# Sums of weight blocks: made in DRAM ahead of the feed-forward stage instead of in SBUF within it

## The diff under test

The sums s1 to s4 of all down blocks are made in a DRAM tensor of 8 MB, in 64 transfers of 512 KB that GpSimd issues: a copy or an accumulate of half a quarter's blocks each. One is issued behind each of the 24 conv tiles, nine in each of the four delta-rule groups, and four behind the last one. In batches of alternating parity, GpSimd waits for the batch before the last to have landed. The feed-forward stage then loads a sum like any other block, in order, into a ring of eight half-size buffers. The accumulating loads in that stage and the buffer of s3 are gone. The sums of features are made later: in each feature pair only the first sum is made at once, and the other three behind the first weight copies or, for the first pair of the next quarter, inside the down blocks; TensorE waits for each part of the features by itself.

```diff
+def sum_plan():
+
+
+    stages = (("copy1", "copy3"), ("add1", "add3"), ("copy2",), ("add2",), ("copy4",), ("add4",))
+    plan = [(j + 2 * n, kind, j) for n, kinds in enumerate(stages) for j in range(8) for kind in kinds]
+    return sorted(plan, key=lambda step: step[0])
+
+
+SUMS = sum_plan()
+
+
+def sums_before(batch, parity):
+
+    return sum(b < batch and b % 2 == parity for b, _, _ in SUMS)
...
-    w_s3 = sb("w_s3", [P, 4, P], at=r_ds + 25984)
...
+    w_sums = nc.dram_tensor("w_sums", [4, 4, P, 4, 4, P], F32, kind="Internal").ap()
...
+        if name[0] == "s":
+            return w_sums[int(name[1]) - 1, q, :, i]
...
+    def raw_block(k):
+
+        _, _, width, at = ITEMS[k]
+        v = w_raw.rearrange("p s (h k) c -> p (s h) k c", h=2)
+        return w_raw[:, at // 2 % RAW, :, :] if width == 2 else v[:, at % (2 * RAW)]
+
+    def landed(k):
+
+        h = ITEMS[k][3] % (2 * RAW)
+        return half_full[h], ADA_IN + 16 * sum(at % (2 * RAW) == h for _, _, _, at in ITEMS[2:k + 1])
...
+    def parts_before(j, blk):
+
+
+        return 3 * j + {3: 1, 0: 1, 2: 2, 1: 2, 4: 3, 5: 3, 6: 3}[blk] + (j == 15 and blk > 4)
...
+        for k in range(2, len(ITEMS)):
+            p, name, width, at = ITEMS[k]
+            if at < 2 * RAW:
+                sp.wait_ge(S["w_lo_done"], N_FF - RAW + (at + width) // 2)
             else:
-                sp.wait_ge(S["w_lo_done"], split_items(p - 2, "a" if PAIRS[p - 2][0] == "up" else "w12"))
-            sp.dma_start(w_raw[:, 2 * (p % 2), :, :], w_block(p, "w1")).then_inc(first_full[p % 2], 16)
-
-        def load_second(p):
-            if PAIRS[p][0] == "up":
-                if p == 1:
-                    sp.wait_ge(S["w_lo_done"], N_FF)
-                else:
-                    sp.wait_ge(S["w_lo_done"], split_items(p - 2, "b" if PAIRS[p - 2][0] == "up" else "w22"))
-                sp.dma_start(w_raw[:, 2 * (p % 2) + 1, :, :], w_block(p, "b", 1)).then_inc(second_full[p % 2], 16)
-                return
-            sp.wait_ge(S["w_lo_done"], split_items(p - 2, "b" if PAIRS[p - 2][0] == "up" else "s4"))
-            sp.dma_start(raw_block(p, "s1"), w_block(p, "w21")).then_inc(sum_full[p % 2], 16)
-            if PAIRS[p - 2][0] == "down":
-                sp.wait_ge(S["w_lo_done"], split_items(p - 2, "w22"))
-            sp.dma_start(raw_block(p, "w22"), w_block(p, "w22")).then_inc(second_full[p % 2], 16)
-
-        def load_s3(p):
-            if p > DOWN[0]:
-                sp.wait_ge(S["w_lo_done"], split_items(DOWN[DOWN.index(p) - 1], "s3"))
-            sp.dma_start(w_s3[:, :, :], w_block(p, "w21")).then_inc(s3_full, 16)
-
-        for p in range(1, len(PAIRS)):
-            load_first(p)
-            if PAIRS[p - 1][0] == "down":
-                load_s3(p - 1)
-            load_second(p)
-        load_s3(len(PAIRS) - 1)
+                last = max(m for m in range(len(ITEMS)) if ITEMS[m][3] < at + width - 2 * RAW)
+                sp.wait_ge(S["w_lo_done"], N_FF + last + 1)
+            if name[0] == "s":
+                for batch in (2 * PAIRS[p][1] + 10, 2 * PAIRS[p][1] + 11):
+                    sp.wait_ge(sums_made[batch % 2], 16 * sums_before(batch + 1, batch % 2))
+            sp.dma_start(raw_block(k), w_block(p, name)).then_inc(landed(k)[0], 16)
...
+        def weight_sums(first, last):
+
+            for n in range(first, last):
+                batch, kind, j = SUMS[n]
+                if n == 0 or SUMS[n - 1][0] != batch:
+                    if batch > 1:
+                        pool.wait_ge(sums_made[batch % 2], 16 * sums_before(batch, batch % 2))
+                q, m = j // 2, slice(j % 2 * 2, j % 2 * 2 + 2)
+                out = w_sums[int(kind[-1]) - 1, q, :, :, m]
+                if kind in ("copy2", "copy4"):
+                    source = w_sums[0 if kind == "copy2" else 1, q, :, :, m]
+                    pool.dma_start(out, source).then_inc(sums_made[batch % 2], 16)
+                    continue
+                odd, second = {"copy1": (0, 1), "add1": (1, 1), "copy3": (0, 0), "add3": (0, 1),
+                               "add2": (0, 0), "add4": (1, 0)}[kind]
+                v = w_ff2.rearrange("(k e p) (i t c) -> e t p i k c", e=2, p=P, t=2, c=P)
+                source = v[odd, second, :, :, 4 * q + m.start:4 * q + m.stop]
+                pool.dma_start(out, source, **({"accum_op": ALU.add} if kind[:3] == "add" else {}))\
+                    .then_inc(sums_made[batch % 2], 16)
...
+                weight_sums(2 * i + b, 2 * i + b + 1)
+
+        for i in range(NQKV // 2):
...
             pads(2 * g + 1)
+            weight_sums(NQKV + 9 * g, NQKV + 9 * g + 6)
             tails_of(2 * g + 1)
+            weight_sums(NQKV + 9 * g + 6, NQKV + 9 * g + 9)
...
+        weight_sums(NQKV + 36, len(SUMS))
...
-        def add_block(p, name, source):
-
-            if name == "s3":
-                pool.wait_ge(s3_full, ADA_IN + 16 * loads_before(p, "s3"))
-                pool.dma_start(w_s3[:, :, :], w_block(p, source), accum_op=ALU.add).then_inc(s3_added, 16)
-                return
-            if name == "s1":
-                pool.wait_ge(sum_full[p % 2], ADA_IN + 16 * loads_before(p, "sum"))
-            else:
-                pool.wait_ge(sum_added[p % 2], added(p, "s1" if name == "s2" else "s2"))
-                pool.wait_ge(S["w_lo_done"], split_items(p, "s1" if name == "s2" else "s2"))
-            pool.dma_start(raw_block(p, "s1"), w_block(p, source), accum_op=ALU.add).then_inc(sum_added[p % 2], 16)
-
-        for p in DOWN:
-            q, i = PAIRS[p][1:]
-            if i == 0:
-                add_block(p, "s1", "w22")
-            add_block(p, "s2", "w11")
-            add_block(p, "s3", "w11")
-            if i < 3:
-                add_block(p + 1, "s1", "w22")
-            add_block(p, "s4", "w12")
-            if q == 3 and i == 1:
-                pool.wait_ge(S["mod_done"], 3)
-                pool.wait_ge(S["slot_done"], END[DOWN[-4] - 1, "b"])
-                for e in range(2):
-                    for f in range(2):
-                        pool.tensor_scalar(diag[:, e, f, :], ident[:, :], scales[:, 2, KT - 2 + f, e:e + 1], None, ALU.mult)\
-                            .then_inc(S["diag_done"], 1)
...
-                    pe.wait_ge(S["f_split"], 4 * q + u + 1)
+                    pe.wait_ge(S["f_split"], parts_before(4 * q + u, blk))
...
+        def sums_hi(p):
+
+            j = ups(p)
+            f = f_hi[j % FW]
+            if j == 15:
+                act.wait_ge(S["f_summed"], 3 * j + 2)
+                AC(f[:, 4, :], f_sum[:, 1, :], ACT.Copy).then_inc(S["f_hi_done"], 1)
+                act.wait_ge(S["f_summed"], 3 * j + 3)
+                AC(f[:, 5:7, :], f_sum[:, 2:4, :], ACT.Copy).then_inc(S["f_hi_done"], 1)
+                return
+            act.wait_ge(S["f_summed"], 3 * j + 3)
+            AC(f[:, 4:7, :], f_sum[:, 1:4, :], ACT.Copy).then_inc(S["f_hi_done"], 1)
...
+        def first_sum(j):
+            dve.wait_ge(S["tmp_free"], N_FF + 2 * j + 1 - N_WA + 3)
+            dve.wait_ge(S["f_summed"], 3 * j + 1)
+            TT(f_sum[:, 1, :], ODD[1], f_sum[:, 0, :], ALU.add).then_inc(S["f_summed"], 1)
+
+        def other_sums(j):
+            TT(f_sum[:, 2, :], EVEN[1], ODD[1], ALU.subtract)
+            dve.wait_ge(S["f_summed"], 3 * j + 2)
+            TT(f_sum[:, 3, :], ODD[0], f_sum[:, 1, :], ALU.subtract).then_inc(S["f_summed"], 1)
+
+        def sums_lo(j):
+
+            hi, lo = f_hi[j % FW], f_lo[j % FW]
+            dve.wait_ge(S["f_hi_done"], 3 * j + 3)
+            if j == 15:
+                TT(lo[:, 4, :], f_sum[:, 1, :], hi[:, 4, :].bitcast(F32), ALU.subtract).then_inc(S["f_split"], 1)
+                dve.wait_ge(S["f_hi_done"], 3 * j + 4)
+                TT(lo[:, 5:7, :], f_sum[:, 2:4, :], hi[:, 5:7, :].bitcast(F32), ALU.subtract).then_inc(S["f_split"], 1)
                 return
-            dve.wait_ge(S["f_summed"], 2 * j + 1)
-            ch.note(TT(f_sum[:, 1, :], odd[1], f_sum[:, 0, :], ALU.add))
-            TT(f_sum[:, 2, :], even[1], odd[1], ALU.subtract)
-            ch.wait()
-            TT(f_sum[:, 3, :], odd[0], f_sum[:, 1, :], ALU.subtract).then_inc(S["f_summed"], 1)
-            dve.wait_ge(S["f_hi_done"], 3 * j + 2)
-            TT(lo[:, 1:3, :], acc[:, 1, 0:T].rearrange("p (h c) -> p h c", h=2), hi[:, 1:3, :].bitcast(F32), ALU.subtract)
-            dve.wait_ge(S["f_hi_done"], 3 * j + 3)
-            TT(lo[:, 3:7, :], f_sum[:, :, :], hi[:, 3:7, :].bitcast(F32), ALU.subtract).then_inc(S["f_split"], 1)
+            TT(lo[:, 4:7, :], f_sum[:, 1:4, :], hi[:, 4:7, :].bitcast(F32), ALU.subtract).then_inc(S["f_split"], 1)
...
+            if q < 3 and i == 0 and name == "s4":
+                first_sum(ups(p - 1))
+                other_sums(ups(p - 1))
+            elif q < 3 and i == 1 and name == "w12":
+                sums_lo(ups(p - 2))
```

(149 more changed lines are left out.)

## What the kernel has to compute

```python
h = rmsnorm(x, norm1_g) * (1 + sc1) + sh1
proj = h @ w_in                         # 1024 -> 9232 columns
ya = (pb * conv3(pc * ph)) @ w_a_out
yb = (rmsnorm(delta_rule(silu(conv4(qkv)))) * silu(z)) @ w_b_out
x = x + gt1 * ((sigmoid(ga) * ya + sigmoid(gb) * yb) @ w_o)
h = rmsnorm(x, norm2_g) * (1 + sc2) + sh2
x = x + gt2 * (square(relu(h @ w_ff1)) @ w_ff2)     # 1024 -> 4096 -> 1024
y = rmsnorm(x, final_norm_g) * (1 + scf) + shf
```

## Where the time went without the edit

| | before |
|---|---|
| median of 3 runs | 1277.05 us |
| profiled execution, its time | 1275.4 us |
| its span | 1273.7 us |
| TensorE busy | 1214.7 us (95%) |
| VectorE busy | 756.9 us (59%) |
| ScalarE busy | 480.5 us (38%) |
| GpSimd busy | 203.6 us (16%) |
| moved by DMA | 156.58 MB, 123 GB/s on average |
| chain of waits that ended last | TensorE 81%, DMA 11% (10% in loads of w_ff into w_raw) |

### Its profile

One profiled execution on the slowest core, in us unless ns is written; L12 is line 12 of the kernel. 1 busy time (PEld: TensorE's weight loads), 2 busy tenths in 40 slices (PEclk: granted clock), 3 DMA queues, 4 the chain that ended last, 5 costly groups with the idle time before them and its releaser, 6 DMA issues.

```text
span 1273.7 us, 26942 instructions
## 1 busy us (share of the span) xinstructions
PE 1214.7 (95%) x11304; PEld 1154.5 (91%) x11304; DVE 756.9 (59%) x1158; ACT 480.5 (38%) x894; POOL 203.6 (16%) x347
## 2 busy tenths in 40 slices
PE   6999999999999999999999999999799889989986
PEld 3899999999999999999999999799789889988986
DVE  5676656454554545537769964667546555654655
ACT  4574433232222322233343333544324433433454
POOL 4011112103021030111100010014300320230241
PEclk8999999999999999999999999999999999989998
DMA  9632233213122121328745647146853873694583
GB/s 327 226 83 71 80 85 92 61 43 85 51 83 60 48 75 51 93 69 249 229 133 165 238 167 248 51 132 126 153 120 100 145 138 99 123 163 112 109 141 94
DMA packets 224075, 156.58 MB, mean 123 GB/s; under 512 B 6090, under 2 KB 211372, under 8 KB 222680
## 3 DMA queue, kind: packets, MB, share of 16 engines
q1 hardware_dynamic: 182932, 109.56, 29.7%
q0 software_dynamic: 40768, 45.26, 17.3%
q10 hardware_dynamic: 260, 0.10, 0.0%
HBM read 149.00 MB, written 5.90 MB: 122 GB/s over the span
## 4 chain that ended last, share of the span: by engine, by line
PE 81%; DMA 11%; DVE 3%; ACT 2%; issue 2%; SPq 1%; DVEq 0%; ACTq 0%; POOLq 0%
PE gp L790 49%; PE gp L1196 15%; DMA w_raw<-in_w_ff 10%; PE gp L1234 3%; PE dp L1020 2%; DVE w_lo L2230 1%; PE dp L1030 1%; DMA ada_w<-in_ada_w 1%; ACT w_hi L1653 1%; PE gp L816 1%; PE dp L1087 1%; PE dp L1053 1%; PE dp L1080 1%; PE dp L1072 1%; PE dp L1032 1%
## 5 line engine op out<-in xcount | busy, mean ns | idle before, releaser
L790 PE MATMUL gp<-a_hi,w_hi 128*128 128x288 f32 x1408 | 312.1, 303 | 0.3 <-DVE w_lo L1781 0.3
L790 PE MATMUL gp<-a_hi,w_lo 128*128 128x288 f32 x1408 | 301.5, 296 | 0.0
L790 PE MATMUL gp<-a_lo,w_hi 128*128 128x288 f32 x1408 | 301.3, 296 | 0.0
L790 PEld LDWEIGHTS gp<-a_hi,w_hi 128*128 128x128 f32 x1408 | 224.8, 189 | 11.6 <-issue 6.1
L790 PEld LDWEIGHTS gp<-a_hi,w_lo 128*128 128x128 f32 x1408 | 226.7, 189 | 0.0
L790 PEld LDWEIGHTS gp<-a_lo,w_hi 128*128 128x128 f32 x1408 | 226.5, 189 | 0.0
L1781 DVE TENSOR_TENSOR w_lo<-w_raw,w_hi 128x1024 fp32r<-128x1024 f32 x98 | 120.2, 1227 | 101.2 <-ACT w_hi L1324 100.3
L1234 PE MATMUL gp<-f_hi,w_hi 128*128 128x288 f32 x448 | 140.1, 313 | 37.2 <-ACT keep L1687 29.5
L2230 DVE TENSOR_TENSOR w_lo<-w_raw,w_hi 128x512 fp32r<-128x512 f32 (+1 forms) x126 | 101.9, 816 | 82.4 <-ACT w_hi L1653 81.3
L1234 PE MATMUL gp<-f_lo,w_hi 128*128 128x288 f32 x448 | 137.0, 306 | 0.0
L1234 PE MATMUL gp<-f_hi,w_lo 128*128 128x288 f32 x448 | 136.6, 305 | 0.0
(11 more groups left out here) (345 smaller groups left out, 1760.7 us busy)
## 6 DMA issues: line engine op xcount, KB each, us to landing
w_raw<-in_w_in SPq DMA_DIRECT2D x72, 512.0 KB, 3.8
w_raw<-in_w_ff SPq DMA_DIRECT2D x48, 512.0 KB, 4.1
ada_half<-in_ada_w POOLq DMA_DIRECT2D x32, 512.0 KB, 4.6
w_raw<-in_w_ff POOLq DMA_DIRECT2D x48, 256.0 KB, 5.3
ada_w<-in_ada_w SPq DMA_DIRECT2D x16, 512.0 KB, 9.8
w_raw<-in_w_ff SPq DMA_DIRECT2D x32, 256.0 KB, 3.5
w_raw<-in_w_a_out SPq DMA_DIRECT2D x8, 512.0 KB, 4.3
w_raw<-in_w_b_out SPq DMA_DIRECT2D x8, 512.0 KB, 4.0
```

The costliest lines, as they stand in the source:

```text
L790: last = T_.matmul(gp[:, 2 * b + h, 0:HALF], wp[:, b, k, :], ap[:, k, h * HALF:(h + 1) * HALF], start=(k == 0 and wp is w_hi and ap is hi) ...
```

## Measured

The edit saved 3.8% of the run time.

The kernel after took 1226.82 us (median of 4 runs, 1225.86 to 1227.80) against 1274.80 us before (4 runs, 1272.19 to 1278.63): 0.9621 of the time, with a 95% interval from 0.9590 to 0.9653, or 48 us less.

What follows compares the result with a forecast made beforehand. The prediction took one chain of load, add, split and load again through one buffer to pace the down blocks, where TensorE has the most work. It summed 1277 - 29 - 4 + 2 = 1246 us, range 1232 to 1268 us.

Steps and rivals of the forecast that it cites:

- What set the time: Feed-forward down blocks: load, add, split and load again form one chain through one buffer, which sets their pace.
- the size of both gains: Feed-forward stage: about 29 us of TensorE's waiting back, and about 4 us from the clock no longer falling.
- The clock's term: Feed-forward stage from 900 us: 20 us held 93 matmuls at 0.91, undisturbed 156 at 1.00; about 4 us gained.
- The wait's term: Before the second product's matmuls: about 29 of 37.2 us back, as ScalarE and VectorE keep in-order work between blocks.
- The cost of the new transfers: 64 transfers in projections and delta rule: up to 2.7 us an issue, covered by GpSimd's waits except 2 us.
- The rival: Delta rule: GpSimd hands masks and pads late, half of 36 issues on the path, 49 us more, 1295 us; slower 0.09.

## Review

### Why the prediction came out too high

**What set the time: right in the main.** The forecast said that loading, adding, splitting and loading again through one buffer set the pace of the feed-forward stage's second product. This waiting in turn is the main cause of the 48 us, though it ran through two buffers that GpSimd's and ScalarE's order tied together. TensorE's wait before those matmuls fell from 37.2 to 4.4 us. With waiting in turn put back on plain loads alone, the changed kernel took 1289.75 us (one run) and the wait was 48.6 us. With 64 loads of before put back beside the work, 61 of them accumulating and nothing waiting for them, it took 1226.20 us, as fast as the changed kernel, although their traffic delayed the needed loads from 3.2 to about 4.9 us.

**How the 48 us divide.** With the accumulating loads of the old kernel made plain, and their additions left out, it took 1251.29 us: so 23.7 us go with the shorter way from issue to landing (3.9 us against 5.3) and the lighter traffic. On the chain that ended last, such a load stands about once for each of the 16 down pairs. With the sums from DRAM, but the features' sums made as before, the kernel took 1235.32 us: another 16.0 us come with taking the chain away. The features' sums moved behind the first weight copies give the last 8.5 us.

**The step that failed: the size of both gains.** The forecast counted 29 us of waiting given back, and "about 4 us from the clock no longer falling". Both were too small, and that is most of its miss of 19 us. What each came to can be read from the starts of the same 2820 matmuls and transposes of the feed-forward stage, all behind its first 96 matmuls. At full clock they start 0.13 us apart. Here "gaps" is what intervals of over 0.3 us hold beyond that, and "slow" what the shorter intervals hold beyond it while the granted clock was down (their median is 0.24 us):

| | first start to last, us | gaps, us | slow, us |
|---|---|---|---|
| before | 428.3 | 43.8 | 10.2 |
| before, with plain loads for the accumulating ones | 405.7 | 29.1 | 1.2 |
| changed, features' sums as before | 389.6 | 13.5 | 0.9 |
| changed | 381.1 | 6.6 | 0.0 |
| changed, loads in turn again | 443.9 | 55.7 | 12.1 |

**The clock's term.** It was about 10 us and not 4. The forecast had looked at one stretch of 20 us at 0.91 and took it for nearly the whole, but the clock fell in all four quarters, and in 10 us as low as 0.66. From 850 to 1250 us the mean clock of the old kernel was 0.93 in four of the eight stretches of 50 us, which is 14 us of full-speed time; in a part of it TensorE stood still and lost nothing more. The two levels are 2.4 and 1.2 GHz; the falls lay in the down blocks, where TensorE idled, and in the same places of the new kernel the clock stayed at 1.00, as these stretches of it show (length; TensorE's busy us first):

```profile
890.00:900.00 10.00, 10.00 (x78) 10.00 (x77) 9.05 (x20) 5.21 (x9) 0.00 (x0) 1.00 0.55 160
900.00:910.00 10.00, 10.00 (x78) 10.00 (x77) 7.89 (x17) 4.83 (x10) 0.00 (x0) 1.00 0.60 174
```

With plain loads in the old kernel 9.0 of the 10.2 us were gone already: its waits were shorter, not absent. The Trainium skill (TensorE: Matmul & The Clock Gate, Part 1) says that a gate gives TensorE one of two clocks by how busy it has recently been; the rows here agree. So a wait could cost twice, once while it lasted and once in the matmuls behind it.

Neither the page's mean clock nor TensorE's busy time gives this term. By the mean clocks the old kernel lost (1 - 0.979) x 1273.7 = 26.7 us and the new one (1 - 0.992) x 1224.2 = 9.8 us; the difference of 17 us holds some 3 us at the launch and at the end, and time in which TensorE stood still. That its busy time fell by nearly as much, 17.5 us, does not confirm it: with plain loads in the old kernel the mean clock was 0.991, all but that of the changed kernel, and its busy time 1204.6 us, 7.4 us longer.

**The wait's term.** By the row of the second product, 32.8 of the 37.2 us came back; by the starts, about 37 of 43.8. The row is lower because it counts TensorE as busy until the last matmul before a wait has ended. The forecast held 8 us back, because ScalarE and VectorE work in order, but the same change took part of that in-order work out of the way. It gave no term to the features' sums; undoing them alone cost 8.5 us, and their wait was part of the 37.2 us: 10.1 us stayed with them as before, 4.4 with them moved.

**The cost of the new transfers: right in kind.** The forecast estimated up to 2.7 us for an issue; it was 2.41 or 2.03. It set down 2 us for what GpSimd's waits would not cover; the feed-forward stage began at 812.9 us instead of 814.1, so no loss is seen. The rival, in which GpSimd hands masks and pads late and the time is 1295 us, didn't happen: the waits that were to cover the issues shrank (122.4 to 65.9 us for the products' tails) but didn't run out.

**The sum.** The profiled executions took 1275.4 us before and 1225.9 after, 49.5 us less. Of these, 37 are gaps, 10 are matmuls at the lower clock, and some 2 lie ahead of these starts and behind them; the forecast had 29, 4 and a loss of 2.

### What to carry to other kernels

Look for buffers that one block after another goes through (load, modify, consume, load again) when the engine with the most work waits: the links in turn can set the pace. Follow the chain through the orders of the issuing and copying engines too, not within one buffer only. Moving the modifying to an earlier stage whose DMA engines have time to spare (shares of 0.20 to 0.33 from 50 to 500 us here), into a form that is loaded like anything else, takes the links away even if it moves more bytes (here 181.75 MB instead of 156.58). When you size such a gain, add to TensorE's waits what its matmuls lost at the lower clock behind them, over all stretches in which the change acts and not from one; the starts of the matmuls show both.

### What was not expected of the hardware

- The waits were paid for a second time: 43.8 us of gaps between matmuls, and 10.2 us more in matmuls that started 0.24 us apart in place of 0.13 at the lower clock. Shorter waits (29.1 us of gaps) brought nearly all of the second part back.
- An accumulating load of 256 KB into SBUF landed 5.3 us after its issue began (median), a plain one of the same block from the same queue 3.9 us; the issue alone took 1.37 and 0.75 us.
- DMA engines at a share of 1.26 and 246 GB/s in a 10 us stretch cost nothing where the loads ran up to eight half buffers ahead.
- A change that seemed to be tidying, three sums of features made later, was worth 8.5 us: with the sums made at once, ScalarE's copy of a bank stood behind them in its order.
